# An encoder block on eight cores: row sums of the first norm taken on ScalarE from x rows, and weight units 1 to 3 split earlier in the stream

**Profiler page.** One profiled execution on the slowest core, in us unless ns is written; L12 is line 12 of the kernel. 1 busy time (PEld: TensorE's weight loads), 2 busy tenths in 40 slices (PEclk: granted clock), 3 DMA queues, 4 the chain that ended last, 5 costly groups with the idle time before them and its releaser, 6 DMA issues.

```text
span 284.4 us, 3911 instructions; the slowest of 8 cores (281.2 to 284.4 us)
## 1 busy us (share of the span) xinstructions
PE 268.7 (95%) x1531; PEld 234.5 (82%) x1531; DVE 185.6 (65%) x331; ACT 137.3 (48%) x232; POOL 42.3 (15%) x38
## 2 busy tenths in 40 slices
PE   7969999999999998879999999999999899999990
PEld 6848888988889997668889989899898798888880
DVE  2389961814554977779596585775856455878556
ACT  3396214413335665547661944736556434353430
POOL 2079520000000795001010110000000000000000
PEclk9989999999999999999999999999999999999998
DMA  6998042979849644346624222210004987542004
GB/s 151 308 345 267 40 151 74 166 132 220 299 115 304 230 119 152 127 141 220 201 96 148 76 74 84 73 69 2 0 0 142 276 297 255 214 149 76 0 0 149
DMA packets 12466, 42.25 MB, mean 149 GB/s; under 512 B 1424, under 2 KB 2448, under 8 KB 12320
## 3 DMA queue, kind: packets, MB, share of 16 engines
q1 hardware_dynamic: 11088, 36.18, 39.1%
q10 hardware_dynamic: 1360, 5.82, 9.2%
HBM read 40.92 MB, written 4.22 MB: 159 GB/s over the span
## 4 chain that ended last, share of the span: by engine, by line
PE 75%; DVE 9%; DMA 6%; ACT 5%; issue 2%; SPq 1%; POOLq 0%; POOL 0%; DVEq 0%; ACTq 0%
PE ps L803 19%; PE ps L805 19%; PE ps L804 19%; PE ps L885 5%; DVE act_lo L570 4%; DMA xt_raw<-xt 3%; DVE w_lo L516 3%; ACT act_hi L372 3%; DMA w_raw<-w 2%; PE ps L854 2%; PE ps L856 2%; PE ps L865 2%; ACT w_hi L339 1%; PE ps L893 1%; PE ps L877 1%
## 5 line engine op out<-in xcount | busy, mean ns | idle before, releaser
L339 ACT ACTIVATE w_hi<-w_raw 128x1024 fp32r<-128x1024 f32 x57 | 59.8, 1056 | 65.5 <-PE ps L805 62.3
L516 DVE TENSOR_TENSOR w_lo<-w_raw,w_hi 128x1024 fp32r<-128x1024 f32 x57 | 73.1, 1287 | 22.7 <-ACT w_hi L339 22.5
L803 PE MATMUL ps<-w_hi,act_hi 128*128 128x512 f32 x170 | 69.9, 411 | 5.4 <-DVE w_lo L516 5.4
L805 PE MATMUL ps<-w_hi,act_lo 128*128 128x512 f32 x170 | 67.2, 395 | 0.0
L804 PE MATMUL ps<-w_lo,act_hi 128*128 128x512 f32 x170 | 67.0, 394 | 0.0
L803 PE MATMUL ps<-act_hi,w_hi 128*128 128x256 f32 (+2 forms) x144 | 44.8, 311 | 1.1 <-DVE w_lo L516 1.1
L804 PE MATMUL ps<-act_lo,w_hi 128*128 128x256 f32 (+2 forms) x144 | 44.8, 311 | 0.0
L805 PE MATMUL ps<-act_hi,w_lo 128*128 128x256 f32 (+2 forms) x144 | 44.5, 309 | 0.0
L803 PEld LDWEIGHTS ps<-w_hi,act_hi 128*128 128x128 f32 x170 | 32.4, 191 | 12.6 <-DVE w_lo L516 6.7
L805 PEld LDWEIGHTS ps<-w_hi,act_lo 128*128 128x128 f32 x170 | 32.3, 190 | 7.2
L804 PEld LDWEIGHTS ps<-w_lo,act_hi 128*128 128x128 f32 x170 | 32.4, 190 | 5.9
(11 more groups left out here) (126 smaller groups left out, 377.7 us busy)
## 6 DMA issues: line engine op xcount, KB each, us to landing
w_raw<-w SPq DMA_DIRECT2D x57, 512.0 KB, 4.3
rel_rows<-rel_line ACTq DMA_DIRECT2D x1, 3072.0 KB, 24.2
xt_raw<-xt SPq DMA_DIRECT2D x7, 384.0 KB, 10.4
bias<-rel_rows ACTq DMA_DIRECT2D x1, 2560.0 KB, 13.7
x_rows<-x_own SPq DMA_DIRECT2D x2, 512.0 KB, 6.8
out<-out_rows SPq DMA_DIRECT2D x4, 192.0 KB, 1.9
w_raw<-w SPq DMA_DIRECT2D x2, 256.0 KB, 4.8
gpost<-g_post SPq DMA_DIRECT2D x1, 512.0 KB, 4.9
```

What stands on the lines that cost most here:

```text
L339: act.activation(w_hi[:, u % SLOTS, :], w_raw[:, u % RAW_SLOTS, :], ACT.Copy).then_inc(hi_ready, 1)
L516: dve.tensor_tensor(w_lo[:, u % SLOTS, :], w_raw[:, u % RAW_SLOTS, :], as_f32(w_hi[:, u % SLOTS, :]), ALU.subtract).then_inc(lo_ready, 1)
L803: pe.matmul(out_ap, lh, rh, start=start, stop=False)
L805: return pe.matmul(out_ap, ll, rh, start=False, stop=stop)
```

**Starting point.**

| | us |
|---|---|
| median of 3 runs | 287.41 (287.02 to 318.46) |
| the profiled execution | 286.43 |
| its span on the slowest core (core 2) | 284.4 |
| spans of the eight cores | 281.2 to 284.4 |
| PE busy | 268.7 (95%) |
| DVE busy | 185.6 (65%) |
| ACT busy | 137.3 (48%) |
| POOL busy | 42.3 (15%) |

**Computes.**

```
h    = x * rsqrt(mean(x*x) + 1e-6) * g_pre
proj = h @ W_in                      # q, k, v, z of two attentions, and merge gates
y_A  = banded attention with relative bias (8 heads) * silu(z_A)
y_B  = sliding-window attention with sinks (8 q, 2 kv heads) * silu(z_B)
m    = sigmoid(g_A) * (y_A @ W_A) + sigmoid(g_B) * (y_B @ W_B)
out  = x + RMSNorm_post(m @ W_out)
```

**Patch.** SP now also loads the slab's rows as they are (not transposed), six tiles of 128 x 1024 (512 KB each), between piece 7 of x and weight unit 4. ACT squares each tile in one instruction whose accumulator leaves the row sum in a column of `ssx`. The tiles lie in the memory of `k_a`, which nothing else uses yet. `var` is computed from `ssx`. GpSimd's seven adds, ACT's eight squares of pieces and PE's products with ones at line 941 are gone. Units 1, 2 and 3 are split behind pieces 1, 3 and 5 on both ACT and DVE, where before units 1 and 2 stood behind pieces 2 and 4, and unit 3 behind all of them. On DVE the `var` to `diag` sequence now stands ahead of the remainders of units 4, 5 and 6.

```diff
@@ SP
             load_x(6)
             load_x(7)
+            for tile in range(TS):
+                sp.dma_start(x_sq[:, tile, :], x_in[tile]).then_inc(rows_full[tile], 16)
             load_w(4)
             load_w(5)
@@ GpSimd
-            for k in range(1, KT):
-                pool.wait_ge(x_squared, k + 1)
-                if k > 1:
-                    pool.wait_ge(x_summed, k - 1)
-                pool.tensor_tensor(sumsq[:, :], sumsq[:, :], squares_x[:, k % 2, :], ALU.add).then_inc(x_summed, 1)
@@ ACT
-            def x_square(k):
-                if k >= 3:
-                    act.wait_ge(x_summed, k - 2)
-                act.activation(squares_x[:, k % 2, :] if k else sumsq[:, :], xt[:, k, :], ACT.Square).then_inc(x_squared, 1)
+            def x_square(tile):
+                act.wait_ge(rows_full[tile], 16)
+                act.activation(x_sq[:, tile, :], x_sq[:, tile, :], ACT.Square,
+                               accum_out=ssx[:, tile:tile + 1]).then_inc(x_squared, 1)
...
             for k in range(1, KT):
                 act.wait_ge(x_full[k], 16)
                 x_high(k)
-                x_square(k - 1)
-                if k in (2, 4):
-                    split_hi(k // 2)
-            x_square(KT - 1)
-            for u in range(3, 6):
+                if k % 2 and k < 2 * U_KB - 2:
+                    split_hi(k // 2 + 1)
+            for tile in range(TS):
+                x_square(tile)
+            for u in range(4, 6):
                 split_hi(u)
@@ DVE
             for k in range(1, KT):
                 x_low(k)
-                if k in (2, 4):
-                    split_lo(k // 2)
+                if k % 2 and k < 2 * U_KB - 2:
+                    split_lo(k // 2 + 1)
...
-            for u in range(3, 5):
-                split_lo(u)
-            dve.wait_ge(ssx_done, 1)
-            dve.tensor_scalar(var[:, :], ps[:, 7, 0:2 * TS].rearrange("p (t i) -> p t i", i=2)[:, :, 0],
-                              1.0 / D, EPS, ALU.mult, ALU.add).then_inc(var_x, 1)
+            dve.wait_ge(x_squared, TS)
+            dve.tensor_scalar(var[:, :], ssx[:, :], 1.0 / D, EPS, ALU.mult, ALU.add).then_inc(var_x, 1)
...
-            split_lo(5)
-            split_lo(6)
+            for u in range(4, 7):
+                split_lo(u)
@@ PE
             for u in range(U_VA, U_KB):
-                if u == U_KB - 1:
-                    pe.wait_ge(x_summed, KT - 1)
-                    pe.wait_ge(consts, 3)
-                    for tile in range(TS):
-                        mm = pe.matmul(ps[:, BANK_COLS + 1, 2 * tile:2 * tile + 2], sumsq[:, tile * P:tile * P + P],
-                                       ones[:, 0:2], start=True, stop=True)
-                    mm.then_inc(ssx_done, 1)
```

More of the change, by code:

```diff
@@ L79, in build_program @@
     xt_in = dram("xt", (KT, P, SLAB))
-    x_in = dram("x_own", (TO, P, D))
+    x_in = dram("x_rows", (TS, P, D))
     w_in = dram("w", (UNITS, P, UNIT))
@@ L112, in build_program @@
         z = over("z", [P, TO, 2, HALF], xt_at + TO * G_GROUPS * HALF * 4)
-        k_a, _ = sb("k_a", [P, NH, SLAB], F32R)
+        k_a, k_a_at = sb("k_a", [P, NH, SLAB], F32R)
+        x_sq = over("x_sq", [P, TS, D], k_a_at)
         k_b, _ = sb("k_b", [P, 2, B_SLAB], F32R)
@@ L129, in build_program @@
         pb, pb_at = sb("pb", [P, 2, 2, B_KEYS])
-        sumsq = over("sumsq", [P, SLAB], pa_at)
         v_stage = over("v_stage", [P, B_SLAB], pa_at)
-        squares_x = over("squares_x", [P, 2, SLAB], pa_at + SLAB * 4)
         diag = over("diag", [P, TS, P], pa_at + SLAB * 4)
@@ L163, in build_program @@
         mhalf, _ = sb("mhalf", [P, TS])
+        ssx, _ = sb("ssx", [P, TS])
         var, _ = sb("var", [P, TS])
@@ L192, in build_program @@
         x_first = sem("x_first")
-        x_hi, x_lo, x_squared, x_summed = sem("x_hi"), sem("x_lo"), sem("x_squared"), sem("x_summed")
+        x_hi, x_lo, x_squared = sem("x_hi"), sem("x_lo"), sem("x_squared")
+        rows_full = [sem(f"rows_full{tile}") for tile in range(TS)]
         consts, ident_zero, ident_ready = sem("consts"), sem("ident_zero"), sem("ident_ready")
@@ L196, in build_program @@
             sem("dist_line"), sem("dist_abs"), sem("dist_ready"), sem("nsink_ready")
-        ssx_done, var_x, pow_x, newton, rstd_ready = \
-            sem("ssx_done"), sem("var_x"), sem("pow_x"), sem("newton"), sem("rstd_ready")
+        var_x, pow_x, newton, rstd_ready = \
+            sem("var_x"), sem("pow_x"), sem("newton"), sem("rstd_ready")
         diag_ready, cols_done, cols_read = sem("diag_ready"), sem("cols_done"), sem("cols_read")
@@ L264, in _ @@
             for t in range(TO):
-                sp.dma_start(x_rows[:, t, :], x_in[t]).then_inc(tail_full, 16)
+                sp.dma_start(x_rows[:, t, :], x_in[TH + t]).then_inc(tail_full, 16)
             for u in range(U_O, UNITS):
@@ L1126, in lay_out @@
                      "xt": np.ascontiguousarray(slab.T.reshape(KT, P, SLAB)),
-                     "x_own": np.ascontiguousarray(x[0, first:first + OWN].reshape(TO, P, D)),
+                     "x_rows": np.ascontiguousarray(slab.reshape(TS, P, D)),
                      "small": np.ascontiguousarray(small)})
```

**Estimate beforehand.** PE was taken as the bound, busy 95% of the span. Core 7's terms, 1.6 + 1.35 + 0.3 - 0.5, gave 2.75 us; the span fell 3.1 us to 281.3, forecasting 284.3 us against the 287.41 median, range 281.8 to 286.5.

**Outcome.** Faster: a run takes 1.6% less time than it did.

In some executions the cores of one die, or one pair of its cores, are granted a lower clock and take some per cent longer; the ratios below leave these out, and five of six executions of each kernel remain here. The changed kernel takes 0.984 of the time of the kernel before, with a 95% interval of 0.9816 to 0.9865. The medians of all six are 282.41 us and 287.18 us. So the change saves about 4.6 us. The forecast was 3.1.

A forecast was written before the change was run, and what follows sets the result against it.

The forecast's parts named there:

- What bounds the kernel: Whole kernel: PE busy 95% of the span; only its waits and own work count, faster ACT, DVE or POOL worth nothing.
- Part 1: PE's wait at piece 2: splitting unit 1 behind piece 1 removes it, 2.8 us on core 2, 1.6 on core 7.
- Part 3: POOL's seven adds and ACT's eight squares go: only the sum chain waits for them, worth nothing beyond Part 1.
- Part 2: PE's products with ones at line 941 go: 1.23 + 0.12 = 1.35 us gained on every core.
- Parts 4 and 5: Row tile loads, sums and `diag`: sixth tile at 31.7, `diag` at 36.6, PE at 36.1, so it waits 0.5 us.
- Part 6: Clock on core 2 from 15 to 25 us: low level goes with the idle, 1.7 us; nothing on core 7.
- (a): Rival: row tiles land 1 to 3 us later and become the bound; 285.4 to 287.4 us, chance 0.13.
- (b): Rival: row tiles land so late that the kernel is slower than before, 289.8 us at 200 GB/s; chance 0.04.
- The sum: Core 2 gains 5.3 us, core 7 2.75; slowest then like core 7, span 284.4 to 281.3, by 3.1 us.
- main branch: The forecast case, a gain of 2 to 4.5 us; chance 0.66.
- rival (c): More than forecast, cores like 7 gaining from the late y wait or low clock; 281 to 283 us, chance 0.11.
- What a measurement can tell: Measurement limit: a change under 2% (5.7 us) can hardly be told from none; chance of staying within it 0.91.

The follow-up runs named there:

- e2: Changed kernel with units 1 to 3 split at their old places, sums still from x rows; ratio 0.9853 to the kernel before.
- e10: Changed kernel with the units split at the old places, timed once more in another set; ratio 0.9875 to the kernel before.
- e1: Kernel before with only the new places of units 1 to 3, sums still by piece; ratio 0.9968 to the kernel before.
- e3: Changed kernel with seven GpSimd adds of 128x768 back, into memory nobody reads; ratio 0.9869 to the kernel before.
- e4: Changed kernel with six products with ones back on PE ahead of unit 3, on constants; ratio 0.9932 to the kernel before.
- e9: The changed kernel itself, unaltered, timed again in another set; ratio 0.9843 to the kernel before.
- e5: Changed kernel with the six row tile loads behind weight units 4 and 5 instead of ahead of them; ratio 1.0005 to the kernel before.
- e7: Changed kernel with 12 instead of 8 warm-up products at PE's start; ratio 0.9859 to the kernel before.
- e8: Changed kernel with 12 warm-up products and the `diag` products in the middle of piece 7; ratio 0.9843 (0.9778 to 0.9907) to the kernel before.
- e12: Changed kernel with 12 warm-up products and the `diag` products in the middle of piece 7, in another set; ratio 0.9826, median 281.53 us.

**Why the prediction was right, and where its size was off.**

- *What bounds the kernel*: right that only PE's waits and its own work count: POOL's busy time fell by 15.8 us and DVE's by 10.2, and the time by 4.6. Wrong is the sentence drawn from it, that a faster ACT, DVE or POOL is worth nothing by itself. It is worth something where a wait of PE hangs on them, and e2 and e10 show that most of the gain came this way.
- *Part 1, unit 1 split behind piece 1, 1.6 to 2.8 us*: the wait went, but the cause was put down to the wrong edit. The new places alone bring 0.9 us (e1), and without them 3.6 to 4.2 of the 4.6 us are there (e2, e10). The wait had two causes in a row, a place and a loaded path (a square on ACT, a slowed remainder on DVE), and removing the second was enough on five cores of eight in both profiles, whose starts were 0.4 to 0.8 us later than that of before.
- *Part 3, the adds and squares are worth nothing beyond part 1*: wrong. The adds make DVE twice as slow (e3), and through the late sums and slow remainders they were what PE met next when part 1 was made alone (e1). The sign was in the earlier trace rows: a wait of 0.3 us for `diag` means that whatever PE gains ahead of it is waited off, unless `diag` comes earlier too. The sums from x rows bring nearly all of the gain by themselves, the new places very little.
- *Part 2, 1.35 us*: right in the trace (1.23 + 0.12 again in e4, 1.4 in the stage); the timed value of e4 is larger and not settled.
- *Parts 4 and 5*: the sixth tile was put at 31.7 and landed between 30.7 and 32.35 on the five cores where ACT waited for it; `diag` was put at 36.6 and was ready at 35.5 (core 2) to 37.7 (core 6), 36.4 by the mean. A square took 1.14 us (1.06 + 0.18, less the overlap) for 1.15. The wait of 0.5 us that was taken off the gain was real on one core of eight only (0.6 us, core 0; in e9 two cores, 0.8 and 1.6), since PE reaches these products at 36.0 to 39.0 where the sum has 36.1 from core 2, and on the early cores 2 and 3 `diag` was early as well. "No slack" was right, as e5 shows.
- *Part 6, the clock*: right that the low clock on core 2 goes. Its weight for rivals (a) and (b) was missed: I priced a us of lateness at one us, and in e5 a stage longer by 3.1 us cost 4.6.
- *The sum*: the step that failed in size is the choice of core 7 as the one that stays slowest. Of the four slow cores it had the smallest wait at piece 2, 1.3 us, where the eight cores lose 1.0 to 2.5. Which core is slowest changes from execution to execution; in the two profiles the slow ones are 2, 1, 5 and 7 before, and 6, 1 and 5 after. The mean of the cores was the better guide. Their waits at piece 2 average 1.7; with 0.27, 1.35 and 0.3 this is 3.6, and 4.1 was measured in the stage. Of the 4.6 us in the time, 0.5 more may lie in the rest of the kernel (242.6 to 242.1), where the late wait for y is shorter; this is within what two profiles can differ by and was not tested.
- *The rivals*: by the prediction's own division 4.6 us lies just outside its main branch (2 to 4.5) and at the low end of rival (c), which named the late wait for y and a low clock. The wait for y falls on the slow cores: before, cores 1, 2, 5 and 7 have 0.8 to 1.7 us of it and the other four none; after, cores 1, 5 and 6 have 0.5 to 1.0. The longest of them was on the very core that the sum went by, core 7:

```profile
PE ps L865 <- DVE yT_lo L644: 1.7, 1, 1.7
```

  Why the slow cores meet it, and why it is shorter after, is not shown.
- *What a measurement can tell*: the prediction took 2% for the limit. The intervals here are a quarter of a per cent to either side, and a gain of 1.6% was told from none.

**What to carry to other kernels.**

A wait that follows a place in a hand-written order often has a second cause in the load of the same path; take each edit out alone before crediting one. A second wait behind the first, however short, tells what is met next: find what its releaser hangs on. Where eight cores run the same program and the slowest counts, sum an edit over the mean of the cores, and look at the chance that a wait of 2.5 us or more also drops TensorE's clock. A late but needed load belongs ahead of early but patient ones: two weight loads ahead of the row tiles cost the whole gain.

**What the hardware showed that was not expected.**

- Between 15 and 270 us six cores in the profiles were granted a low clock around and behind a single wait, and each lost 1.7 us by the windows: after 2.5 us (core 2 before), 3.7, 3.1 and 3.1 (cores 0, 3 and 6 of e5), 2.6 (core 3 of e7) and 2.5 (core 3 of e8, the wait for y). Cores 1, 2, 4 and 5 of e5, with 2.0 to 3.4 us of wait, lost nothing.
- At the start PE stands idle between its warm-up products and the first piece (0.9 us on core 2 before, `PE ps L952 <- ACT act_hi L342: 0.9, 1, 0.9`). With 8 products the first six matmuls ran at the low level, a median of 0.63 us each, on six cores of eight before and five after; with 12 on none of the sixteen cores of e7 and e12.
- A remainder of 128x1024 on VectorE takes 1.21 to 1.23 us with GpSimd idle and 2.10 to 2.87 beside GpSimd's two-input adds (before, e1 and e3).
